# Matmuls of ones moved in a two-layer trunk: behind each landing matrix of the last expert group, and no longer ahead of the second mixer's norm

## The edit

`keep_warm(n, ps)` issues n matmuls of a 128x128 tile of ones. The 18 in `norm(2)` are removed. In the last group of each layer, 8 are issued behind the wait for each matrix but the last: three times ahead of gate, three times ahead of up, and twice ahead of down (none behind its first matrix). They write PSUM regions which the real matmuls then overwrite. The groups before the last and the optional extra blocks get none.

```diff
+        WARM = 8
 ...
             def norm(k):
-                if k == 2:
-                    keep_warm(18, bank[2])
                 for b in range(NB):
 ...
-                def gate_or_up(k, sems, at, weights, wait_loaded, finish):
+                def gate_or_up(k, sems, at, weights, wait_loaded, finish, warm=0):
                     for r in range(QE):
                         wait_loaded(k, r)
+                        if r < QE - 1:
+                            keep_warm(warm, up_ps if k else gate_ps)
                     for c in range(KC):
 ...
-                def down(sems, at, weights, wait_loaded, finish):
+                def down(sems, at, weights, wait_loaded, finish, warm=0):
                     pe.wait_ge(*sems.count("ht", at))
                     for r in range(QE):
                         wait_loaded(2, r)
+                        if 0 < r < QE - 1:
+                            keep_warm(warm, bank[1])
                     for n in range(2):
 ...
-                    gate_or_up(0, main, at, weights, wait_loaded, finish)
-                    gate_or_up(1, main, at, weights, wait_loaded, finish)
+                    warm = WARM if i == NQ - 1 else 0
+                    gate_or_up(0, main, at, weights, wait_loaded, finish, warm)
+                    gate_or_up(1, main, at, weights, wait_loaded, finish, warm)
 ...
-                    down(main, at, weights, wait_loaded, finish)
+                    down(main, at, weights, wait_loaded, finish, warm)
```

## The computation

```python
def hier_moe(xn, ...):            # top-1 of 4 groups, then top-2 of its 8 experts
    ...
    for e in range(MOE_EXPERTS):  # 32 experts, D_MODEL 1024, MOE_FF 256
        hid = jax.nn.silu(xf @ w_gate[e]) * (xf @ w_up[e])
        y = y + combine[:, e:e + 1] * (hid @ w_down[e]).astype(f32)
    ...

def reference(x, ...):
    h = x
    for layer in range(DEPTH):    # 2
        hn = rmsnorm(h, norm_mix[layer])
        mix = mixer_ab(...) if layer % 2 == 0 else mixer_cd(...)
        h = h + mix
        h = h + hier_moe(rmsnorm(h, norm_ffn[layer]), ...)
    return rmsnorm(h, norm_final)
```

## The kernel as it stood

| | |
|---|---|
| time, median of 3 | 842.71 us (840.76 to 847.02) |
| profiled execution, time / span | 844.74 / 843.0 us |
| mean granted TensorE clock | 0.914 |
| PE busy / DMA, mean over the span | 701.2 us (83%) / 286 GB/s |
| chain that ended last | PE 34%, DMA 31%, DVE 25%, issue 5% |

### Its profile

One profiled execution on the slowest core, in us unless ns is written; L12 is line 12 of the kernel. 1 busy time (PEld: TensorE's weight loads), 2 busy tenths in 40 slices (PEclk: granted clock), 3 DMA queues, 4 the chain that ended last, 5 costly groups with the idle time before them and its releaser, 6 DMA issues.

```text
span 843.0 us, 12848 instructions
## 1 busy us (share of the span) xinstructions
PE 701.2 (83%) x5541; PEld 511.3 (61%) x5541; DVE 347.8 (41%) x793; ACT 158.6 (19%) x224; POOL 121.1 (14%) x84
## 2 busy tenths in 40 slices
PE   8866997979996987977699879679999969779775
PEld 6866887876663663553387666456876636536531
DVE  3495759564301110110229999974643011011102
ACT  4541333540000000000211021253200000000002
POOL 5462452140000000000002153410000000000000
PEclk9996998979999998988999899999999989889887
DMA  9987345607999999999993121217379999999991
GB/s 291 254 234 269 109 151 199 229 21 300 398 421 421 421 419 421 421 421 415 350 342 103 50 101 51 80 33 304 111 285 386 422 421 421 421 421 420 419 412 63
DMA packets 68181, 240.91 MB, mean 286 GB/s; under 512 B 15484, under 2 KB 40088, under 8 KB 43544
## 3 DMA queue, kind: packets, MB, share of 16 engines
q1 hardware_dynamic: 66968, 237.92, 73.0%
q10 hardware_dynamic: 1152, 2.11, 0.7%
HBM read 238.96 MB, written 1.05 MB: 285 GB/s over the span
## 4 chain that ended last, share of the span: by engine, by line
PE 34%; DMA 31%; DVE 25%; issue 5%; SPq 2%; ACT 2%; POOL 0%; DVEq 0%; POOLq 0%; ACTq 0%
DMA ring<-in_moe_w_up_dram 27%; PE pair L1563 9%; PE pair L1549 6%; DMA ring<-in_moe_w_down_dram 5%; PE pair L1669 3%; PE pair L1588 3%; PE pair L1504 3%; SPq L428 2%; PE bank L1504 2%; DVE XN L1354 2%; PE pair L1464 2%; PE bank L1601 2%; DVE arena L1361 1%; DVE XN L1332 1%; DVE XN L1316 1%
## 5 line engine op out<-in xcount | busy, mean ns | idle before, releaser
L1563 PE MATMUL pair<-ring,arena 128*32 128x256 f32 x2048 | 137.7, 430 | 52.2 <-DMA ring<-in_moe_w_up_dram 52.1
L1563 PEld LDWEIGHTS pair<-ring,arena 128*32 128x32 f32 x2048 | 75.2, 123 | 118.0 <-issue 89.0
L1549 PEld LDWEIGHTS pair<-arena,XN 128*128 128x128 f32 x512 | 123.0, 334 | 6.9 <-issue 5.8
L1549 PE MATMUL pair<-arena,XN 128*128 128x128 f32 x512 | 126.0, 408 | 0.9 <-DVE arena L989 0.9
L1015 DVE TENSOR_TENSOR arena<-arena,pair 128x256 f32<-128x256 f32 x16 | 6.7, 421 | 258.1 <-PE pair L1563 258.1
L1588 PE MATMUL pair<-ring,arena 128*32 128x512 f32 x464 | 61.0, 621 | 13.4 <-DVE arena L1007 8.6
L523 POOL TENSOR_TENSOR ring_lo<-ring,hi_parts 128x1024 fp32r<-128x1024 f32 x26 | 62.1, 2398 | 64.3 <-ACT hi_parts L659 64.0
L1669 PE MATMUL pair<-hi_parts 128*128 128x256 f32 x208 | 62.5, 300 | 5.6 <-DVE XT_lo L1088 2.4
L1007 DVE TENSOR_TENSOR arena<-pair,NW 128x512 f32<-128x512 f32 x32 | 22.1, 692 | 102.5 <-PE pair L1549 102.5
L610 ACT ACTIVATE arena<-pair 128x512 f32<-128x512 f32 x16 | 9.6, 597 | 289.5 <-PE pair L1588 289.5
L1601 PE MATMUL bank<-arena 128*128 128x512 f32 x128 | 59.2, 605 | 0.0
(11 more groups left out here) (371 smaller groups left out, 979.1 us busy)
## 6 DMA issues: line engine op xcount, KB each, us to landing
ring<-in_moe_w_gate_dram SPq DMA_DIRECT2D x64, 1024.0 KB, 17.6
ring<-in_moe_w_up_dram SPq DMA_DIRECT2D x64, 1024.0 KB, 18.5
ring<-in_moe_w_down_dram SPq DMA_DIRECT2D x58, 1024.0 KB, 16.9
ring<-in_ab_w_in_dram SPq DMA_DIRECT2D x14, 1024.0 KB, 10.5
ring<-in_cd_w_in_dram SPq DMA_DIRECT2D x10, 1024.0 KB, 12.5
arena<-in_moe_w_down_dram SPq DMA_DIRECT2D x6, 1024.0 KB, 6.8
ring<-in_ab_w_out_dram SPq DMA_DIRECT2D x4, 1024.0 KB, 12.6
ring<-in_cd_w_out_dram SPq DMA_DIRECT2D x4, 1024.0 KB, 7.7
```

Source lines behind the costliest of these rows:

```text
L1549: ins = mm(bank[c // 4][:, (c % 4) * P:(c % 4 + 1) * P], xc[:, b, c, :], S[:, b], start=b == 0, stop=b == NB - 1)
L1563: ins = mm((up_ps if k else gate_ps)[cols_of[r], :], XG[:, c, cols_of[r]], w[:, c, :], start=c == 0, stop=c == KC - 1)
```

## A guess before measuring

In each layer's last group TensorE was taken to be behind its matrices only at two points. Layer 1 +3.2 us, layer 0 +5.5 and norm -5.0 (net +0.5) sum to +3.7: 846.4 us, 8 in 10 between 841.5 and 850.

## Timing with the edit

New time over old: 1.0045, so close to no change.

| | before | after |
|---|---|---|
| time, median | 843.63 us (14 runs) | 847.17 us (14 runs) |
| ratio, 95% interval | | 1.0045 (1.0024 to 1.0067), 3.8 us |
| span of the profiled execution | 843.0 us | 847.6 us |
| mean granted TensorE clock | 0.914 | 0.934 |
| PE busy / DMA | 701.2 us / 286 GB/s | 713.3 us / 284 GB/s |

The account below looks back on a forecast made before the run.

Parts of the forecast that it names:

- The main mechanism: Last group of each layer: ones behind a wait already satisfied are pure work; in layer 1, 14.4 us against 6.3 idle.
- Layer 1: Last expert group of layer 1: ones delay the end of down from 831.37 to 834.6 us, +3.2 us.
- Layer 0: Last group of layer 0: up ends 4.0 us later, down, already at full clock, 5.5 us later.
- The norm: Second mixer's norm: removing 18 ones saves 4.1 to 5.8 us of 7.6, taken as 5.0, after low clock and gap.
- Passing on: After layer 0 and the norm: their net +0.5 us is passed on by the chain of VectorE behind it.
- The other side: Norm and layer 1: removal saves 7.6 us against 5.5, ones hide better in layer 1, giving 840 us.

## Afterwards

### Why the prediction was right

The forecast was a slight slowdown, 3.7 us, from three terms: 3.2 us lost in the last group of layer 1, 5.5 us lost in that of layer 0, and 5.0 us won back where the 18 matmuls of ones ahead of the norm had stood on the path. Measured were 3.8 us (ratio 1.0045, 1.0024 to 1.0067). The main mechanism, ones that delay TensorE where no wait is left to fill, was right. The sizes of two terms rest on single executions, and there luck helped, as is said below.

**The main cause: ones put behind waits that were already over.** When TensorE reached the last group of layer 1 in the kernel before, all its gate matrices had landed, and the gate matmuls started without a wait at 807.2 us; in layer 0 they started without one too, at 384.3. The 24 ones ahead of them are two instructions each and took 5.45 us of TensorE's time. So the 24 ahead of up began 9.0 us into the group, where before the last up matrix had landed 7.8 us into it. They had no wait left to fill. Taking only the 24 ahead of gate out of the changed kernel brought the time from 1.0045 to 0.9908 of the kernel before, 11.5 us, and made a gain out of the loss. Both last groups shrank by about 5.45 us, from 27.3 to 21.9.

**Layer 1, forecast +3.2 us, measured +3.3.** The group took 27.34 us instead of 24.08. The gain was real and was counted: up fell from 6.27 to 3.66 us and down from 6.45 to 3.64, as the granted clock of the stretch rose from 0.72 to 1.00. The clock gave 5.4 us. The ones ran 14.8 us, and only the 6.3 us of waits for the up and down matrices (4.17 and 2.17) could take them up, less 0.3 us in which TensorE still waits for a copy ahead of down. That leaves 3.4 us, close to the 3.3. In the one other profile whose last group of layer 1 has no ones the group took 24.55 us, and against that the ones cost 2.8. The Trainium skill, page "TensorE: Matmul & The Clock Gate", section "What's actually happening", says the array passes only half its clock pulses by default and that activity lifts this; the trace agrees: the 64 instructions of up took 3.66 us behind the ones and 6.27 us behind 4.17 us of idle, at a granted clock of 1.00 and 0.57.

**Layer 0, forecast +5.5 us, measured +5.5 between the two profiles.** 27.34 instead of 21.82 us: in the profile of before the down matmuls already ran at full clock (3.64 us), so ones had nothing to win there; at up they won 2.2 us (5.90 to 3.66). That profile was a favourable one for this term. In two more kernels whose last group of layer 0 is the same code without ones, down took 5.16 and 5.34 us, the wait for its last matrix ended 1 to 2 us later, and the group took 25.3 and 24.5 us. With that, the ones cost 2 to 3 us, not 5.5. By the times, leaving the ones out of layer 0 alone took the changed kernel from 1.0045 to 0.9991, 4.6 us, with an interval of 3 to 4 us on either side. The size of this term is thus known only roughly; in every profile the group took longer with all of the ones than with none. That the forecast and the profiles agree on 5.5 is in part luck, since the forecast was made from that same favourable profile.

**The norm, forecast -5.0 us, measured -4.9 between the two profiles.** From the start of the last combine to the end of the first projection it was 25.1 us before and 20.3 after. With the removal alone the kernel took 0.9956 of the time before (0.9921 to 0.9991), 3.7 us less, so the 18 ones cost more than they gave. They too stood behind something that was already over: in the kernel before, the first half of the normed rows, which the first transposes wait for, was ready at 413.50 us, and the ones began at 414.27.

```profile
412.06 1.44 DVE L806 TENSOR_SCALAR XN<-H,rinv 128x1024 f32<-128x1024 f32 x1
414.27 4.63 PE L1436 MATMUL pair<-ones 128*128 128x128 f32 x25 [4.42 <-issue]
```

The transposes began 7.8 us sooner behind the combine. Of that, 2.9 us came back: 1.4 between the start of the transposes and that of the first projection (3.5 us instead of 2.1), and 1.5 in the first projection, of which 0.8 was an issue gap and 0.7 low clock. The forecast had 7.6 us to save, 2 us given back to the low clock, which was 2.1, and part of the earlier 1.60 us gap, which was 0.8. Two of its figures are slightly off: from rows ready at 414.35 to transposes at 421.84 is 7.5 us, not 7.6, and what is left of it is then 3.9 to 5.5 us, not 4.1 to 5.8; the 5.0 that it took lies in both ranges. Over three more executions without these ones the stretch took between 18.8 and 22.7 us, so this term is 2.4 to 6.3 us by execution, and its agreement to a tenth is luck as well. By the times the terms are +3.3 (from the profiles), +4.6 and -3.7, in sum 4.2: layer 0 and the norm may each have been forecast about 1 us too large, with the two errors cancelling; the intervals of both, 3 us and more, don't settle it.

**Passing on.** The delay of layer 0 was forecast to pass to the end along the chain of VectorE. In the profiles layer 0's last group began 0.9 us later, for no reason that the change gives, the end of the first projection was 1.6 us later, the first gather of layer 1's experts 1.9 (604.99 to 606.86), and the last group 1.4. That fits a small delay that passes on, but does not show it: from the first projection to the last group the six profiles took between 374.5 and 376.9 us with the same code. That a delay of layer 0 reaches the end is borne out by the times, where leaving the ones out of layer 0 alone took 4.6 us off.

**The other side.** The way named for a faster kernel was that the removal would save all of 7.6 us and the ones in layer 1 would hide better. The first happened in no profile: the most that the stretch at the norm saved was 6.3 us. The second happened only without the ones ahead of gate: there the others lay almost wholly in the waits, and the time was 0.9908 of before.

### What to carry to other kernels

Matmuls of ones that keep the clock up belong only into time in which TensorE would idle. So read in the timeline, for each wait in the code, whether TensorE really stood there. A semaphore already reached stops nothing, and ones behind it are plain work. Here the same idea, cut to the waits that exist, was worth -0.9% instead of +0.45%; the removal of the 18 ones by itself gave -0.4% of that. Compare what the clock gives back (1.5 to 2.8 us for each block of up or down matmuls that had run at low clock here) with what the ones run beyond the wait, and take both from more than one execution, since which block falls into the low clock changes from run to run.

### What was not expected of the hardware

- A pause can be followed by low clock or not. In the kernel with only the 18 ones removed the clock was at 0.54 for the transposes, rose to 1.00 about 1 us before a 1.91 us issue gap (time in which TensorE waited for nothing that the profile shows), and was at 0.56 for the 3.9 us after it: 56 instructions of the projection took 8.04 us. In the kernel with no ones ahead of gate all 64 took 7.31 us, with no gap. But in the kernel with ones in layer 1 only, 56 of them took 6.41 us at a clock of 1.00 behind a gap of 1.79 us. So the gap may have cost more than its length in the first, which was not tried by itself, and it did not in the last.
- After the last combine of layer 0 TensorE starts again 4.2 to 4.6 us after its last matmul, which is 7.9 to 8.3 us after the combine began, in the profiles of all six kernels (before, after and the four variants). Between the two it loads a register and branches on it. In two of them ones come next, which wait for nothing. In the other four transposes come next, which wait for the first half of the normed rows, and that was ready 0.6 to 0.9 us before they started (419.93 and 420.50 us in the changed kernel). So it seems not to be the rows that set this start; what does is open. The Trainium skill, page "Runtime: NRT & Kernel Launch", section "Instruction fetch mechanics", says that a taken branch whose target isn't in the pages of instructions at hand forces a fetch before execution goes on; no run here shows whether this branch is one of those.
